# Bias table spread over eight distant partitions and kept on chip, x loaded once in passes 0 to 2, old keys and values loaded in the last pass

## The edit

The bias moves from `xin` to `extra` and is loaded once, in pass 0. With it the samples' scratch, which is laid over the bias, moves to `extra`. `xin` keeps x in passes 0 to 2. In the last pass the samples' old keys and values are loaded into `xin` behind the first norm, so that pass alone loads x a second time. They come as whole caches of 128 rows; the new row replaces row 0, and the samples' bias is ordered to match. The table of the bias has every head's row four times, and the store to DRAM reads partitions 0, 4, ..., 28 in place of 0 to 7. GpSimd's queue in pass 0 keeps the copies from cache to output.

```diff
@@ -35,6 +35,7 @@
 AG = AH // AKV
+SPREAD = 4
 W = 128
...
@@ -251,9 +252,9 @@
         z = arena[:, 0:NT * ZW].rearrange("p (t n) -> p t n", t=NT)
-        bias = xin[:, :, :].rearrange("p t n -> p (t n)")
         early = arena[:, NT * ZW + 2048:NT * ZW + 2048 + EARLY * TOK].rearrange("p (u n) -> p u n", u=EARLY)
         extra = arena[:, NT * ZW:NT * ZW + 2048]
+        bias = extra
         ring = arena[:, NT * ZW + 2048:NT * ZW + 2048 + RING * 2 * D].rearrange("p (r n) -> p r n", r=RING)
@@ -290,7 +291,7 @@
         ROUNDS, RP = 4, NP // 4
-        Ks, Vs = (extra[:, D * i:D * (i + 1)].rearrange("p (n d) -> p n d", n=NS) for i in range(2))
+        Ks, Vs = (xin[:, i, :].rearrange("p (n d) -> p n d", n=NS) for i in range(2))
         KTs = T[:, 0:D].rearrange("p (n d) -> p n d", n=NS)
@@ -387,9 +388,10 @@
+            sp.wait_ge(s["kv_in"], 16 * 2)
             for row_, out, c in ((Ks, k_s, 512), (Vs, v_s, V0)):
-                sp.dma_start(row_[W - 1:W, :, :], zs_scr[:, c:c + P].unsqueeze(0)).then_inc(s["k_load"], 16)
-                sp.dma_start(out[:, W - 1, :], zs_scr[:, c:c + P]).then_inc(s["kscr"], 16)
+                sp.dma_start(row_[0:1, :, :], zs_scr[:, c:c + P].unsqueeze(0)).then_inc(s["k_load"], 16)
+                sp.dma_start(out[:, W - 1, :], zs_scr[:, c:c + P]).then_inc(s["outs"], 16)
             sp.dma_start(pool_s[:, HIST - 1, :], zs_scr[:, PIN0:PIN0 + 512]).then_inc(s["outs"], 16)
@@ -432,7 +434,6 @@
             point(LAST, "x", 0)
-            pe.wait_ge(s["caches_in"], 16 * 5)
             pe.wait_ge(s["k_load"], 16 * 2)
@@ -751,7 +752,7 @@
                 sp.wait_ge(s["init_v"], 1)
-                sp.dma_start(T[0:32, 512:520], rel).then_inc(s["setup"], 16)
+                sp.dma_start(T[0:32, 512:512 + SPREAD * AH], rel).then_inc(s["setup"], 16)
                 sp.dma_start(T[:, 0:512], consts[:, C_KEEP:C_ALL]).then_inc(s["setup"], 16)
@@ -798,23 +799,26 @@
-            def load_bias(p):
+            def load_bias():
                 sp.wait_ge(s["scratch_w"], 16)
-                sp.wait_ge(s["xs_ready"], norms(p, 0, len(tiles_of(p))))
                 sp.dma_start(bias, biasfull).then_inc(s["bias_in"], 16)
-            def reload_x(p):
-
-                sp.wait_ge(s["tile_v"], tile.at("L0_ready", NT * (p + 1)))
-                if p == LAST:
-                    sp.wait_ge(s["smp_v"], SMP["v"].at("c_y"))
-                    sp.wait_ge(s["smp_a"], SMP["a"].at("a_ya"))
-                    sp.wait_ge(s["smp_out"], 16 * 2)
-                    sp.dma_start(xin_s, x_sample).then_inc(s["xs_in"], 16)
-                    sp.dma_start(selT, selmat[:, 0:NS]).then_inc(s["sel_in"], 16)
-                    sp.dma_start(sel, selmat[0:NS, NS:NS + P]).then_inc(s["sel_in"], 16)
-                sp.dma_start(xin[:, :, :], tiles_from(x_prompt, p)).then_inc(s["x_in"], 16)
+            def load_old_rows():
+
+                sp.wait_ge(s["xs_ready"], norms(LAST, 0, len(tiles_of(LAST))))
+                for rows_, cache in ((Ks, cache_k), (Vs, cache_v)):
+                    sp.dma_start(rows_, cache.rearrange("n k c -> k n c")).then_inc(s["kv_in"], 16)
+
+            def reload_x():
+
+                sp.wait_ge(s["smp_v"], SMP["v"].at("c_y"))
+                sp.wait_ge(s["smp_a"], SMP["a"].at("a_ya"))
+                sp.wait_ge(s["smp_out"], 16 * 2)
+                sp.dma_start(xin_s, x_sample).then_inc(s["xs_in"], 16)
+                sp.dma_start(selT, selmat[:, 0:NS]).then_inc(s["sel_in"], 16)
+                sp.dma_start(sel, selmat[0:NS, NS:NS + P]).then_inc(s["sel_in"], 16)
+                sp.dma_start(xin[:, :, :], tiles_from(x_prompt, LAST)).then_inc(s["x_in"], 16)
@@ -832,20 +836,20 @@
                 sp.wait_ge(s["state_out_sb"], 1)
-                sp.dma_start(c_p.rearrange("h e d -> e h d"), state_out.rearrange("p (h d) -> p h d", h=CH)).then_inc(s["state_stored"], 16)
+                sp.dma_start(c_p.rearrange("h e d -> e h d"), state_out.rearrange("p (h d) -> p h d", h=CH)).then_inc(s["outs"], 16)
                 sp.dma_start(n_p.rearrange("h d -> d h"), CT[:, :, CD], allow_slow_non_contiguous=True).then_inc(s["outs"], 16)
...
                 tiles = len(tiles_of(p))
-                weights(w_z, (HALF, ZP), NZ, s["z_mm"], NZ * tiles_before(p), tiles, [lambda: load_bias(p)] if p else [load_tables], None if p else lambda: load_bias(p))
+                weights(w_z, (HALF, ZP), NZ, s["z_mm"], NZ * tiles_before(p), tiles, {0: [load_tables], LAST: [load_old_rows]}.get(p, ()), None if p else load_bias)
                 if p == 0:
...
                 weights(w_merge, (12, P), 3 * KC, s["br_mm"], 3 * KC * p, 1,
-                        ([store_states, lambda: sample_loads(sp)] if p == LAST else []) + [lambda: reload_x(p)],
+                        [store_states, lambda: sample_loads(sp), reload_x] if p == LAST else (),
                         part=lambda i: (2 / 3 if p == 0 and i < EARLY else 0, 1))
...
@@ -875,7 +877,7 @@
                 pe.wait_ge(s["init_p"], 1)
-                mm(ps[0:AH, 0, 0:384], T[0:33, 512:520], T[0:33, 0:384], start=True, stop=True).then_inc(s["buck_mm"], 1)
+                mm(ps[0:SPREAD * AH, 0, 0:384], T[0:33, 512:512 + SPREAD * AH], T[0:33, 0:384], start=True, stop=True).then_inc(s["buck_mm"], 1)
                 pe.wait_ge(s["buck_sb"], 1)
@@ -1249,7 +1251,7 @@
                 if which == 0:
-                    act.wait_ge(s["x_in"], 16 * (2 * p + 1))
+                    act.wait_ge(s["x_in"], 16 * (p + 1))
                     if p == LAST:
@@ -1285,7 +1287,7 @@
                 act.wait_ge(s["buck_sb"], 1)
-                table = T[0:AH, 1024:1408]
+                table = T[0:SPREAD * AH:SPREAD, 1024:1408]
                 act.dma_start(bass.AP(tensor=biasfull.tensor, offset=0, ap=[[2 * P, AH], [AH * 2 * P, P], [1, 2 * P]]),
@@ -1485,7 +1487,7 @@
             v = nc.vector
-            dve.memset(T[0:33, 512:520], NEG).then_inc(s["init_v"], 1)
+            dve.memset(T[0:33, 512:512 + SPREAD * AH], NEG).then_inc(s["init_v"], 1)
             dve.memset(ones[:, :], 1.0)
@@ -1500,7 +1502,7 @@
                 v.tensor_copy(iota16[:, :], cst[:, C_IOTA:C_IOTA + 16])
-                v.tensor_copy(T[0:AH, 1024:1408], ps[0:AH, 0, 0:384]).then_inc(s["buck_sb"], 1)
+                v.tensor_copy(T[0:SPREAD * AH, 1024:1408], ps[0:SPREAD * AH, 0, 0:384]).then_inc(s["buck_sb"], 1)
@@ -1654,7 +1656,7 @@
                 v.memset(z[:, :, CV0:CV0 + CH * CD1].rearrange("p t (h d) -> p t h d", h=CH)[:, :, :, CD:CD1], 1.0).then_inc(s["ones_set"], 1)
-                dve.wait_ge(s["bias_in"], 16 * (p + 1))
+                dve.wait_ge(s["bias_in"], 16)
                 ident4 = ident.unsqueeze(1).broadcast_to([P, CH, P])
@@ -1839,8 +1841,8 @@
                 tiles = tiles_of(p)
-                dve.wait_ge(s["x_in"], 16 * (2 * p + 2))
                 if p == LAST:
+                    dve.wait_ge(s["x_in"], 16 * (PASSES + 1))
                     dve.wait_ge(s["xs_in"], 16 * 2)
@@ -2023,8 +2025,7 @@
-                for rows_, cache, out in ((Ks, cache_k, k_s), (Vs, cache_v, v_s)):
-                    pool.dma_start(rows_[0:W - 1, :, :], cache[:, 1:W, :].rearrange("n k c -> k n c")).then_inc(s["caches_in"], 16)
+                for cache, out in ((cache_k, k_s), (cache_v, v_s)):
                     pool.dma_start(out[:, 0:W - 1, :], cache[:, 1:W, :]).then_inc(s["caches_in"], 16)
@@ -2084,7 +2085,7 @@
     for i in range(W):
-        C[bucket[W - 1 - i], C_SBUCK + i] = 1.0
+        C[bucket[-i % W], C_SBUCK + i] = 1.0
     selmat = np.zeros((P, NS + P + NS * P), f)
@@ -2129,7 +2130,7 @@
         "st_m": a(np.asarray(state_mlstm_m).reshape(NS * CH, 1)),
-        "rel": rel_bias, "relr": a(np.tile(rel_bias, (1, NS))), "consts": C, "rows": a(rows), "cols": cols,
+        "rel": a(np.repeat(rel_bias, SPREAD, 1)), "relr": a(np.tile(rel_bias, (1, NS))), "consts": C, "rows": a(rows), "cols": cols,
         "gains": a(np.concatenate([np.asarray(norm1_g), np.asarray(norm2_g)], 0)),
```

More of the change, by code:

```diff
@@ L148 @@
 state_out_tr state_out_sb consts_in early_out
-outs w_in0 w_in1 kept zs_out zs_in xs_in sample_y state_stored state_c_stored b_n c_load sel_in bsel_in smp_out c_round0 c_round1 c_round2 c_round3 k_load caches_in kscr smp_a smp_p smp_v
+outs w_in0 w_in1 kept zs_out zs_in xs_in sample_y state_c_stored b_n c_load sel_in bsel_in smp_out c_round0 c_round1 c_round2 c_round3 k_load caches_in kv_in smp_a smp_p smp_v
 stats_v topk_v""".split()
@@ L858, in _ @@
             sp.dma_start(y_s, xin_s).then_inc(s["y_out"], 16)
-            sp.wait_ge(s["outs"], 16 * 3)
-            sp.wait_ge(s["caches_in"], 16 * 5)
-            sp.wait_ge(s["state_stored"], 16)
+            sp.wait_ge(s["outs"], 16 * 6)
+            sp.wait_ge(s["caches_in"], 16 * 3)
             sp.wait_ge(s["state_c_stored"], 16 * 4)
-            sp.wait_ge(s["kscr"], 16 * 2)
             sp.wait_ge(s["y_out"], 16 * (TILES + 1))
```

## The computation

```python
# one layer; prompt: 1024 tokens, sample: 8 single tokens with caches; D_MODEL = 1024
xn = _rmsnorm(x, p['norm1_g'])
z = xn @ p['w_in']
...
if is_prompt:
    ya, k_buf, v_buf = _swa_prompt(q, k, v, p['sink'], rel_bias)   # window 128
else:
    ya, k_buf, v_buf = _swa_sample(q, k, v, st['k'], st['v'], p['sink'], rel_bias)
yb, pool_buf = _pool_mixer(pin, st['pool'], pos0, p['w_pool'], p['pool_scale'])
...
h, C, n, m = _mlstm(qc, kc, vc, ig, lf, st['c'], st['n'], st['m'])
...
x = x + merged @ p['w_out']      # merged: three sigmoid-gated branch products
x = x + _peer(_rmsnorm(x, p['norm2_g']), ...)

# inside the attention of both: the position bias
dist = jnp.arange(WINDOW)[:, None] + WINDOW - jnp.arange(2 * WINDOW)[None, :]   # prompt
bias = jnp.moveaxis(rel_bias[_rel_bucket(dist)].astype(jnp.float32), -1, 0)
logits = jnp.where(valid, logits + bias, -jnp.inf)

# the samples' attention: 128 old rows and the new one, of which 128 are valid
kk = jnp.concatenate([k_buf, k], axis=1)
vv = jnp.concatenate([v_buf, v], axis=1)
valid = (dist >= 0) & (dist < WINDOW)
return out, kk[:, T:], vv[:, T:]

# inside _peer: per token 8 heads x 16 experts, each a row of u and a row of v
act = gelu(einsum('td,thkd->thk', xb, u[experts]))
return einsum('thk,thkd->td', gates * act, v[experts])
```

## Where the time went without the edit

| | |
|---|---|
| median of three runs | 3546.41 us |
| profiled execution | span 3540.2 us |
| TensorE busy | 3065.8 us (87%) |
| VectorE busy | 2327.9 us (66%) |
| DMA | 1309.14 MB, mean 370 GB/s |
| chain that ended last | PE 56%, DMA 27%, DVE 10%, ACT 4%, issue 3%, POOL 1% |
| mean granted TensorE clock | 0.953 |

### Its profile

One profiled execution on the slowest core, in us unless ns is written; L12 is line 12 of the kernel. 1 busy time (PEld: TensorE's weight loads), 2 busy tenths in 40 slices (PEclk: granted clock), 3 DMA queues, 4 the chain that ended last, 5 costly groups with the idle time before them and its releaser, 6 DMA issues.

```text
span 3540.2 us, 31315 instructions
## 1 busy us (share of the span) xinstructions
PE 3065.8 (87%) x9822; PEld 1768.0 (50%) x9822; DVE 2327.9 (66%) x5259; ACT 1082.6 (31%) x3269; POOL 1227.7 (35%) x1043
## 2 busy tenths in 40 slices
PE   7979799989987899989997999988998798777777
PEld 4667554545655544445665644443566453232222
DVE  1331578785566778795566888887667678864444
ACT  1220243342212343442222333343221233332222
POOL 0100244342433334343333433343344335444432
PEclk9999899999998999999998999998999899999999
DMA  5333899999999899999999999998999999999998
GB/s 168 103 119 134 311 416 415 377 399 361 420 419 381 360 383 421 398 394 373 417 420 400 410 421 392 395 387 332 396 420 419 396 376 402 421 416 421 421 421 353
DMA packets 205477, 1309.14 MB, mean 370 GB/s; under 512 B 27106, under 2 KB 29226, under 8 KB 72663
## 3 DMA queue, kind: packets, MB, share of 16 engines
q0 software_dynamic: 152800, 1084.63, 75.2%
q1 hardware_dynamic: 48599, 210.97, 15.4%
q10 hardware_dynamic: 3912, 11.54, 1.0%
HBM read 1292.71 MB, written 15.51 MB: 370 GB/s over the span
## 4 chain that ended last, share of the span: by engine, by line
PE 56%; DMA 27%; DVE 10%; ACT 4%; issue 3%; POOL 1%; ACTq 0%; DVEq 0%; POOLq 0%
PE ps L898 24%; DMA arena<-uv,eidx 20%; PE ps L940 10%; PE ps L1115 6%; PE ps L1153 6%; DVE arena L1561 4%; DMA wbuf<-w_merge 3%; PE ps L1119 3%; PE ps L1136 2%; DMA wbuf<-w_o 2%; DVE xx L1516 1%; PE ps L958 1%; ACT wgt L1240 1%; POOL arena L2049 1%; ACT dgs L1247 1%
## 5 line engine op out<-in xcount | busy, mean ns | idle before, releaser
L2049 POOL DMA_INDIRECT arena<-uv,eidx x1032 | 1212.0, 1174 | 2129.9 <-PE ps L898 1579.8
L898 PE MATMUL ps<-arena,dgs 128*128 128x512 f32 x3196 | 1544.3, 626 | 288.5 <-ACT dgs L1247 268.9
L1561 DVE CUSTOM_DVE_ANT_0 arena<-arena,xx 128x1024 f32<-128x1024 f32 x1024 | 1239.1, 1221 | 625.1 <-DMA arena<-uv,eidx 607.7
L898 PEld LDWEIGHTS ps<-arena,dgs 128*128 128x128 f32 x3196 | 613.9, 199 | 1039.8 <-issue 625.3
L1228 ACT ACTIVATE gel<-dots 128x2 f32<-128x2 f32 x516 | 104.2, 202 | 1417.1 <-DVE dots L1561 1416.5
L940 PE MATMUL ps<-wbuf,xT 128*128 128x420 f32 (+1 forms) x1152 | 426.6, 520 | 12.7 <-DMA wbuf<-w_z 11.9
L1115 PE MATMUL ps<-xT,wbuf 128*128 128x256 f32 (+1 forms) x1344 | 313.9, 387 | 11.0 <-DMA wbuf<-w_merge 9.3
L940 PEld LDWEIGHTS ps<-wbuf,xT 128*128 128x128 f32 (+1 forms) x1152 | 204.6, 180 | 235.6 <-issue 221.5
L1516 DVE SCALAR_TENSOR_TENSOR xx<-arena,wgt,xx 128x1024 f32<-128x1024 f32 x225 | 288.3, 1281 | 46.8 <-ACT wgt L1240 44.2
L1115 PEld LDWEIGHTS ps<-xT,wbuf 128*128 128x128 f32 x1344 | 257.3, 193 | 77.9 <-DMA wbuf<-w_merge 25.3
L1247 ACT ACTIVATE dgs<-cst,wgt 128x128 f32<-128x128 f32 x799 | 286.7, 395 | 16.3
(11 more groups left out here) (367 smaller groups left out, 1976.4 us busy)
## 6 DMA issues: line engine op xcount, KB each, us to landing
wbuf<-w_merge SPq DMA_DIRECT2D x84, 768.0 KB
wbuf<-w_z SPq DMA_DIRECT2D x64, 840.0 KB
wbuf<-w_q SPq DMA_DIRECT2D x64, 512.0 KB
arena<-uv,eidx POOLq DMA_INDIRECT x1032
wbuf<-w_o SPq DMA_DIRECT2D x32, 512.0 KB
xin<-x_prompt SPq DMA_DIRECT2D x8, 1024.0 KB, 9.4
wbuf<-w_merge SPq DMA_DIRECT2D x12, 512.0 KB
grow<-gains SPq DMA_DIRECT2D x8, 512.0 KB
```

The costliest lines, as they stand in the source:

```text
L898: done = mm(ps[:, half, :], dgs[:, j, :], ring[:, j, row_], start=(q == 0), stop=(q == P - 1), skip_group_check=True)
L1561: v.tensor_tensor_reduce(ring[:, j, 0:D], ring[:, j, 0:D], x, 1.0, 0.0, ALU.mult, ALU.add, dots[:, j:j + 1]).then_inc(s["dotted"], 1)
L2049: g.indirect_dma_start(ring[:, j, :], None, uv, bass.IndirectOffsetOnAxis(ap=experts, axis=0)).then_inc(got[j], 16)
```

## On the chip

New time over old: 0.9909, so faster.

The kernel after takes 3509.8 us (median of 4 runs, 3502.46 to 3511.93) against 3541.18 us for the kernel before on the same chip (3532.66 to 3547.11). The ratio is 0.9909, 95% interval [0.9894, 0.9924]: 32 us faster. The profiled executions span 3540.2 us before and 3510.1 us after.

The account below looks back on a forecast made before the run. Bounds: a serial chain of matmuls and weight loads in pass 0, then nearly full DMA engines streaming expert rows from about 390 us. Terms -14 - 3 - 6 + 3 = -20 us from 3546 us gave 3526 us, range 3512 to 3539 us.

Parts of the forecast that it names:

- The spreading of the table: Bias store in pass 0: spread over partitions 0, 4, ..., 28, TensorE's 11.89 us wait and 2.4 us of lower clock vanish, -14 us.
- The cache traffic of pass 0: Pass 0: losing half of the cache traffic and the reload of x saves an estimated 3 us, few waits being long.
- The saved loads of passes 1 and 2: Passes 1 and 2: one bias and one x load fewer each, 4.2 MB, 10 us of full queues, -6 us.
- The last pass: Last pass: bias load swapped for 1 MB of old keys and values in 512-byte pieces ahead of the weights, +3 us.

## Afterwards

### Why the prediction missed

The forecast was 3526 us, 20 us faster, with 3512 us as its lower end; the kernel takes 3509.8 us, 32 us faster by the ratio of the runs taken side by side. The direction was right, the size was not. The step that failed is the price of the old keys and values in pass 0.

**The main cause of the gain is two things in pass 0, where nothing hides a late weight load.** First, the store that spreads the bias table read eight neighbouring partitions and held up the projection weights that were asked for at the same moment. With the table alone put back on partitions 0 to 7 TensorE waited 12.29 us in place of 0.73 us, and the kernel took 3525.02 us, 14 us more than the 3511 us of the kernel after by its ratio beside these runs. Second, the old keys and values, loaded in pass 0 in pieces of 512 bytes on 127 partitions, held up the gate weights. With these loads alone put back the gate weights landed in 8.6 us in place of 3.4 us and the kernel took 3528.05 us, 17 us more; with the same megabyte in pieces of 4 KB on 128 partitions it took 3512.83 us, 2 us more. The two costs, 14 and 17 us, make up 31 of the 32 us.

**The spreading of the table: right.** The prediction gave it 14 us, 11.9 us of wait and 2.4 us of lower clock. The traces show 13.3 us. The prediction read a busy share of 0.50 at 124 GB/s behind the store as a transfer that can't use the engines, and the runs bear that out: with the table on partitions 0, 2, ..., 14 the wait was 4.08 us, between 12.29 us with neighbours and 0.73 us with 0, 4, ..., 28. The Trainium skill, "SBUF — State Buffer", section "Door 1: The DMA port swizzle", says that partitions 0 to 3 share one port, 4 to 7 another, and so on to 28 to 31, so the three tables reach two, four and eight ports. The three waits agree with it.

**The cache traffic of pass 0: the step that failed.** The prediction gave the loss of half of that traffic, together with the reload of x, an estimated 3 us "since few waits there are long"; the traces show 16.3 us in the branches alone, of which 12 came back with the loads of old keys and values alone (the branches took 95.9 us in place of 84.1 us) and 4 stay unexplained. They show nothing for the reload of x: from the first branch matmul of merge to the next norm pass 0 took 126.4 us in both kernels. A step priced like this goes by how full the DMA engines were (85 GB/s, a share of 0.31, from 109 to 146 us) and by single waits of TensorE, 11.4 us in all. What it passes over is the chain of waits, in which four loads of gate weights made up 37.4 us, 8.6 to 11.0 us each. In the kernel after such a load lands in 3.4 us. The trace also had the hint of the cause: the copy of the cache to the output took 37.6 us to land behind the load in small pieces, and 2.2 us without it. The term should have been priced by the latency of the loads beside it, not by bytes.

The Trainium skill, "DMA: Bandwidth & Descriptors", section "Why small descriptors are slow (HBM only)", puts the overhead of a 256-byte descriptor at about 27%. The loads here were slower than that alone would make them: the same 508 to 512 KB of old keys landed in 43.1 us in small pieces (packets of about 256 bytes) and in 4.4 us in pieces of 4 KB. What makes such a load slow and its neighbours late is not shown. The edit that cured it changed the number of pieces, their order in memory and the partitions (127 to 128) along with their size. Issued by ScalarE, a load of the slow form ran at 20 GB/s and a share of 0.07 of the 16 DMA engines, the work of about one of them, and the gate weights beside it landed in 7.0 us; a load confined to few engines would fit this as well as small pieces.

**The saved loads of passes 1 and 2: not confirmed.** The prediction took 6 us for four loads, 4.2 MB. With these alone put back the kernel took 3513.29 us, 2 us more, and passes 1 and 2 were no longer at all in the trace (1700.8 against 1701.9 us). Five other kernels with these two passes as in the kernel after differed by 9 us among themselves (1693.5 to 1702.7 us), so a cost of a few microseconds can't be told from none.

**The last pass: right side, too small.** The prediction gave +3 us for the old rows ahead of the projection weights. The stretch from that load to x's second load took 441.3 us against 434.6 us before, +6.7 us, and in the six other kernels with the change 441.0 to 444.3 us. TensorE's wait of 7.1 us for the projection weights is about as large; no run changed this load alone. The prediction had read that half of these bytes takes 22.6 us to land in pass 0. That figure was probably too short: there the load shared its semaphore with a copy, and with one of its own it took 43.1 us, while the packets of the first 23 us were nearly the same (1787 and 1758).

Added up: -13.3 and -16.3 in pass 0, -4.3 in passes 1 and 2 (within their scatter), +6.7 in the last pass, -2.9 behind it, together -30.1 us between the two profiled executions. The forecast also hung on the first median of the kernel before, 3546.41 us; beside the kernel after it measured 3541.18 us, and 5 us of the distance between 3526 and 3509.8 us are that. Counted from 3541 us the same terms would give 3521 us, and 3509.8 us would have lain within as wide a range; the term for pass 0 would have been too small all the same.

### What to carry to other kernels

Where a kernel has a serial opening with nearly free DMA engines, price a side transfer by what it does to the latency of the weight loads beside it: many pieces of 512 bytes on 127 partitions, or a source on few partition groups, can more than double a neighbour's landing time while the DMA engines are a third to half busy (3.4 to 8.6 us for the gate weights here, and for the projection weights 6.3 to 17.5 us in the chain). Look in the chain of waits for loads that land several times later than their size explains, and ask which small or narrow transfer is in flight then. Whether whole loads of large pieces taken out of a full stream are worth their bytes has to be measured: here 4.2 MB put back cost 1 to 2 us, within noise, where their bytes at full rate are 10 us.

### What the runs showed that was not expected

- Issued by GpSimd, the two loads of 1016 pieces of 512 bytes each became 4096 packets (152800 against 148704 in that queue); issued by ScalarE they became about 2030 (5946 against 3912), for 1.16 and 1.04 MB more in that queue. GpSimd spent 6.9 us on issuing one of them, and 0.7 us with pieces of 4 KB.
- A hardware queue can hold its engine: ScalarE stood 31.2 us in one issue, until the load of small pieces ahead of it in its queue, 508 KB, had drained.
- A wait costs more than itself. After 4.08 us of waiting TensorE's granted clock was 0.66 over the next 9 us, and after 11.89 us it was 0.83 over the next 14 us; with 0.73 us it stayed at 1.00. Of the 6.4 us that the wait of 4.08 us cost against the one of 0.73 us, some 3 are the lower clock.
